# Slots and row gathers ahead of the token scatters, two output weight tiles in the merge stage, and fourteen unused passes ahead of block 0's rows

**Trace summary.** One profiled execution on the slowest core, in us unless ns is written; L12 is line 12 of the kernel. 1 busy time (PEld: TensorE's weight loads), 2 busy tenths in 40 slices (PEclk: granted clock), 3 DMA queues, 4 the chain that ended last, 5 costly groups with the idle time before them and its releaser, 6 DMA issues. The chain is left out here.

```text
span 2109.5 us, 26753 instructions
## 1 busy us (share of the span) xinstructions
PE 1992.9 (94%) x9580; PEld 1612.0 (76%) x9580; DVE 1094.2 (52%) x1264; ACT 879.5 (42%) x1013; POOL 207.3 (10%) x235
## 2 busy tenths in 40 slices
PE   6999999999989999999999999896699999999995
PEld 5999997888868877756666678675588878888874
DVE  5333221111124442146666654456698888889883
ACT  5211112122123332224444442213287777778772
POOL 0000000000000000000000000000422232222221
PEclk9999999999999999989999999997699999999998
DMA  6733435434316656122323224335699999999994
GB/s 136 75 48 42 50 50 57 83 73 86 76 53 160 160 121 152 31 62 62 93 72 83 62 73 166 134 129 199 195 383 384 386 384 380 379 380 382 382 381 145
DMA packets 132000, 356.00 MB, mean 169 GB/s; under 512 B 16737, under 2 KB 75154, under 8 KB 107298
## 3 DMA queue, kind: packets, MB, share of 16 engines
q1 hardware_dynamic: 114530, 301.47, 46.5%
q0 software_dynamic: 17408, 53.70, 9.5%
HBM read 306.04 MB, written 53.29 MB: 170 GB/s over the span
## 5 line engine op out<-in xcount | busy, mean ns | idle before, releaser
L1880 DVE TENSOR_TENSOR ex_wlo<-ex_raw,ex_whi 128x2048 fp32r<-128x2048 f32 x188 | 421.9, 2287 | 68.4 <-ACT ex_whi L1813 68.0
L1813 ACT ACTIVATE ex_whi<-ex_raw 128x2048 fp32r<-128x2048 f32 x186 | 351.1, 1914 | 8.7 <-PE ex_pgate L90 7.3
L332 PE MATMUL cm_o<-h_hi,cm_wlo 128*128 128x342 f32 (+1 forms) x768 | 203.0, 359 | 4.9 <-DVE c_lo L514 4.2
L332 PE MATMUL cm_o<-h_lo,cm_whi 128*128 128x342 f32 (+1 forms) x768 | 201.1, 356 | 0.0
L332 PE MATMUL cm_o<-h_hi,cm_whi 128*128 128x342 f32 (+1 forms) x768 | 200.4, 356 | 0.0
L1076 PE MATMUL at_o<-at_pt,vx 128*128 128x512 f32 (+4 forms) x448 | 180.5, 484 | 0.0
L907 ACT ACTIVATE at_pt<-at_st 128x512 f32<-128x512 f32 (+4 forms) x224 | 101.1, 451 | 189.7 <-PE at_st L1062 148.8
L794 PE MATMUL qk_mm<-qk_wlo,h_hi 128*128 128x512 f32 (+1 forms) x416 | 167.3, 402 | 9.0 <-DVE qk_wlo L677 9.0
L322 DVE TENSOR_TENSOR cm_wlo<-cm_raw,cm_whi 128x1024 fp32r<-128x1024 f32 x48 | 58.6, 1222 | 215.5 <-ACT cm_whi L318 214.4
L795 PE MATMUL qk_mm<-qk_whi,h_lo 128*128 128x512 f32 (+1 forms) x416 | 165.3, 397 | 0.0
L796 PE MATMUL qk_mm<-qk_whi,h_hi 128*128 128x512 f32 (+1 forms) x416 | 164.1, 394 | 0.0
(11 more groups left out here) (304 smaller groups left out, 3653.1 us busy)
## 6 DMA issues: line engine op xcount, KB each, us to landing
ex_raw<-in_w_exp_gate_dram SPq DMA_DIRECT2D x64, 1024.0 KB, 14.1
ex_raw<-in_w_exp_up_dram SPq DMA_DIRECT2D x64, 1024.0 KB, 13.9
ex_raw<-in_w_exp_down_dram SPq DMA_DIRECT2D x64, 1024.0 KB, 14.3
cm_raw<-in_w_in_dram SPq DMA_DIRECT2D x40, 512.0 KB, 8.1
qk_raw<-in_w_in_dram SPq DMA_DIRECT2D x12, 1024.0 KB, 8.5
at_ka<-ka_scratch SPq DMA_DIRECT2D x32, 260.0 KB
qa_scratch<-qk_t POOLq DMA_DIRECT2D x8, 1024.0 KB, 13.3
at_qa<-qa_scratch SPq DMA_DIRECT2D x16, 512.0 KB
```

The costliest lines, as they stand in the source:

```text
L332: last = pe.matmul(out, w[s][:, k, :], y[:, k, c], start=(k == 0 and step == 0), stop=(k == KT - 1 and step == 2))
L1813: act.activation(w_hi[2 * unit + s][:], raw[par][2 * unit + s][:], ACT.Copy).then_inc(whi, 1)
L1880: dve.tensor_tensor(w_lo[par][2 * unit + s][:], raw[par][2 * unit + s][:], f32(high[:]), ALU.subtract).then_inc(wlo, 1)
```

**Old kernel.**

- time, median of 3: 2116.27 us (2114.43 to 2117.39)
- the profiled execution's own time: 2111.2 us
- its span: 2109.5 us
- PE busy: 1992.9 us (94%)
- DVE busy: 1094.2 us (52%)
- ACT busy: 879.5 us (42%)
- POOL busy: 207.3 us (10%)
- HBM traffic over the span: 170 GB/s

**Reference program.**

```python
hn = rms_norm(h, norm1_g[l])
proj = hn @ w_in[l]
b_g, c_g, u, q, k, v, f_logit, ga, gb = jnp.split(proj, split_at, axis=-1)
y_a = short_gated_conv(b_g, c_g, u, conv_w[l]) @ w_conv_out[l]
...
attn = forgetting_attention(q, k, v, f_logit + b_forget[l], q_norm_g[l], k_norm_g[l])
y_b = attn @ w_att_out[l]
y = (jax.nn.sigmoid(ga) * y_a + jax.nn.sigmoid(gb) * y_b) @ w_merge_out[l]
h = h + y
h = h + hierarchical_moe(rms_norm(h, norm2_g[l]), ...)
```

```python
slot_tok = jnp.full((P,), N, jnp.int32).at[dest].set(tok[order])
xs = x_pad[slot_tok].reshape(n_blocks, MOE_BLOCK, D)
def expert_block(args):
    e, xb = args
    h = jax.nn.silu(xb @ w_gate[e]) * (xb @ w_up[e])
    return h @ w_down[e]
```

**Patch.**

- In `conv_merge` TensorE's wait for the convolution's last lower half stands behind the first gate product of each round instead of ahead of all of them.
- In `merge` the first two tiles of w_merge_out are split, and TensorE adds their 24 passes for row tiles 0 and 1 at the stage's end; `residual` then starts these row tiles with the third tile. Their PSUM is shared by both stages.
- In `experts` the weights and destinations are worked out ahead of the expert table, block 1's slots are found ahead of block 0's products, block 1's rows are gathered behind 6 scatters (three of eight token tiles) instead of behind 10, and always with 128 rows; 10 scatters follow instead of 6.
- Fourteen matmul passes whose result nothing reads stand between block 0's slots and its rows.

```diff
@@ -541,10 +541,10 @@
                 pe.wait_ge(evac[2], m + 1)
                 ring.product(pe, 3 * m + 1, 1, hT, thirds_of[1], with_past)
                 ring.product(pe, 3 * m + 2, 2, hT, out_of[2], tokens)
-            pe.wait_ge(conv_lo, KT)
             with pe.Fori(0, KT) as m:
                 pe.wait_ge(evac[0], m + 9)
                 ring.product(pe, 3 * m + 24, 0, hT, out_of[0], tokens)
+                pe.wait_ge(conv_lo, KT)
                 pe.wait_ge(evac[1], m + 9)
                 ring.product(pe, 3 * m + 25, 1, cT, out_of[1], halves)
                 pe.wait_ge(evac[2], 9)
@@ -1103,7 +1103,19 @@
                                 ks=range(KT - 1))
 
 
-def merge(nc, mem, sem, ctx, io, aT, mT, ring, first_out, w_o_quarters):
+EARLY = 2
+
+
+class EarlyOutput:
+
+    def __init__(self, mem, sem):
+        at = ((106496, 110592), (98304, 102400))
+        self.hi = [mem.at(f"rs_ehi{k}", at[k][0], [P, D], F32R) for k in range(EARLY)]
+        self.lo = [mem.at(f"rs_elo{k}", at[k][1], [P, D], F32R) for k in range(EARLY)]
+        self.hi_done, self.lo_done = sem("rs_ehi_done"), sem("rs_elo_done")
+
+
+def merge(nc, mem, sem, ctx, io, aT, mT, ring, first_out, w_o_quarters, w_o_early, py):
     m_hi, m_lo = mT
     base = 65536 + 2 * 4096
     part = [mem.at(f"mg_part{i}", base + 4096 * i, [P, SEQ]) for i in range(2)]
@@ -1147,6 +1159,10 @@
                 for u in range(2):
                     ring.split_hi(act, 2 * i + (u + 2), u, i + 1)
                     merged_hi(2 * i + (u + 1))
+            act.wait_ge(ring.used, KT + 1)
+            act.wait_ge(w_o_quarters[1][0], 16)
+            for k in range(EARLY):
+                act.activation(w_o_early.hi[k][:], w_o_quarters[0][0][:, k, :], ACT.Copy).then_inc(w_o_early.hi_done, 1)
             merged_hi(KT - 1)
 
         @block.vector
@@ -1168,6 +1184,10 @@
                 for u in range(2):
                     ring.split_lo(dve, 2 * i + (u + 2), u)
                     merged_lo(2 * i + (u + 1), 1 - u, i + u)
+            for k in range(EARLY):
+                dve.wait_ge(w_o_early.hi_done, k + 1)
+                dve.tensor_tensor(w_o_early.lo[k][:], w_o_quarters[0][0][:, k, :], f32(w_o_early.hi[k][:]),
+                                  ALU.subtract).then_inc(w_o_early.lo_done, 1)
             merged_lo(KT - 1, 1, KT // 2 - 1)
 
         @block.tensor
@@ -1181,6 +1201,14 @@
             with pe.Fori(1, KT // 2) as i:
                 for u in range(2):
                     both(2 * i + u, u)
+            pe.wait_ge(w_o_early.lo_done, EARLY)
+            pe.wait_ge(lo_done, KT - 1)
+            for k in range(EARLY):
+                for t in range(2):
+                    rows = slice(t * P, (t + 1) * P)
+                    for c in halves:
+                        split3(pe, py[t][:, c], m_hi[:, k, rows], m_lo[:, k, rows], w_o_early.hi[k][:, c],
+                               w_o_early.lo[k][:, c], k == 0, False)
 
 
 GATE, UP, DOWN = 0, 1, 2
...
@@ -1301,6 +1330,7 @@
                          (self.pair[:, :, 0:1], self.iott[:].unsqueeze(2))):
             self.link(dve, dve.tensor_copy(dst, src))
         self.link(dve, dve.memset(self.step128[:, 0:1, 0:1], -1.0))
+        self.link(dve, dve.tensor_scalar(self.next_slot[:], self.slot[:], float(P), None, ALU.add))
         self.link(dve, dve.tensor_scalar(self.pidx128[:], self.pidx[:], float(P), None, ALU.mult))
         self.link(dve, dve.tensor_scalar(self.spare_f[:], self.pidx[:], float(SEQ), None, ALU.add))
         self.link(dve, dve.tensor_scalar(self.minus_spare[:], self.spare_f[:], -1.0, None, ALU.mult))
@@ -1345,7 +1375,7 @@
         link(dve.tensor_tensor(self.dm[:, tiles], self.m2[:], self.m1[:], ALU.subtract))
 
 
-def residual(nc, mem, sem, ctx, io, mT, x2, logits, retired, first_raw, acc_stored, router, first_block):
+def residual(nc, mem, sem, ctx, io, mT, x2, logits, retired, first_raw, acc_stored, router, first_block, py, turn_out):
 
 
     m_hi, m_lo = mT
@@ -1368,8 +1398,7 @@
     fold = mem.at("rs_fold", base + 9536, [2 * NR, NR])
     wr_hi, wr_lo = wr_both[:, :, 0:NR], wr_both[:, :, NR:2 * NR]
     ident = io["ident"]
-    py = [ctx.enter_context(nc.psum_tensor(f"rs_y{i}", [P, D], F32)) for i in range(2)]
-    pT = ctx.enter_context(nc.psum_tensor("rs_T", [P, KT, P], F32))
+    pT = turn_out[:, :].rearrange("p (k q) -> p k q", k=KT)
     pl = ctx.enter_context(nc.psum_tensor("rs_l", [P, BANK], F32))
     names = ("consts_in", "whi", "wlo", "y_done", "x2_done", "squared", "rms", "recip", "xn_done",
              "turned", "t_hi", "t_lo", "logits_mm", "logits_done", "xn_stored", "wr_hi", "wr_lo",
@@ -1563,7 +1592,7 @@
                 pe.matmul(pl[:, P:P + NR], by_part[:], fold[:], start=True, stop=True).then_inc(folded, 1)
 
             first, second = range(KT // 2), range(KT // 2, KT)
-            product((0, 1))
+            product((0, 1), range(EARLY, KT))
             product((2,))
             route(0)
             product((3,), first)
@@ -1594,6 +1623,9 @@
         for c in range(2):
             pool.indirect_dma_start(io["tokens"], bass.IndirectOffsetOnAxis(ap=dest[:, c, t:t + 1], axis=0),
                                     pay[:, c, t, :], None).then_inc(scattered, 16)
+
+
+WARM = 14
 
 
 def experts(nc, mem, sem, ctx, io, logits, dest, pay, table, scattered, acc_stored, router, tiles):
...
@@ -1756,12 +1788,8 @@
 
             def load_x(b, par):
 
-                if not early(b, 2):
-                    gate(pool, x_turned, b - 1, pool_passed)
-                if early(b, 2):
-                    pool.wait_ge(tokens_done, 2)
-                else:
-                    gate(pool, token_in, 16 * b - 16, pool_passed)
+                gate(pool, x_turned, b - 1, pool_passed)
+                gate(pool, token_in, 16 * b - 16, pool_passed)
                 move_rows(pool, b, lambda n: pool.indirect_dma_start(
                     x_sb[par][0:n, :], None, io["xn"],
                     bass.IndirectOffsetOnAxis(ap=slot_in[par][0:n, 0:1], axis=0)).then_inc(x_in, 16))
@@ -1784,13 +1812,15 @@
                         x_sb[0][:], None, io["xn"],
                         bass.IndirectOffsetOnAxis(ap=slot_in[0][:, 0:1], axis=0)).then_inc(x_in, 16)
                     pool.wait_ge(dest_done, 1)
-                    scatter_tokens(pool, io, dest, pay, range(5), scattered)
-                    pool.wait_ge(x_clear, 1)
-                    pool.wait_ge(tab_in, 16)
-                if left:
+                    scatter_tokens(pool, io, dest, pay, range(3), scattered)
+                    pool.wait_ge(tokens_done, 2)
+                    pool.indirect_dma_start(
+                        x_sb[1][:], None, io["xn"],
+                        bass.IndirectOffsetOnAxis(ap=slot_in[1][:, 0:1], axis=0)).then_inc(x_in, 16)
+                elif left:
                     load_x(b + 1, 1 - par)
                 if early(b, 1):
-                    scatter_tokens(pool, io, dest, pay, range(5, NB), scattered)
+                    scatter_tokens(pool, io, dest, pay, range(3, NB), scattered)
                     pool.wait_ge(scattered, 16 * 2 * NB)
                 if left > 1:
                     load_tokens(b + 2, par)
@@ -1944,7 +1974,19 @@
             link(dve.tensor_tensor_scan(bend[:], ones[:, 0:NE], nblk[:], 0.0, ALU.mult, ALU.add))
             link(dve.tensor_tensor(bst[:], bend[:], nblk[:], ALU.subtract))
             link(dve.tensor_scalar(bst128[:], bst[:], float(P), None, ALU.mult))
+            dve.wait_ge(e4_done, 1)
+            link(dve.tensor_reduce(gsum[:], e4[:], AX.X, ALU.add))
+            dve.wait_ge(em_done, 1)
+            link(dve.scalar_tensor_tensor(out=w1[:], in0=em[:], scalar=1.0, in1=gsum[:], op0=ALU.add, op1=ALU.mult))
+            link(dve.reciprocal(weights[:, 0], w1[:]))
+            link(dve.tensor_tensor(weights[:, 1], weights[:, 0], em[:], ALU.mult))
             slot_token(0)
+
+            link(dve.tensor_tensor(pos[:], pos[:], bst128[:].unsqueeze(2).to_broadcast([P, NE, NB]), ALU.add))
+            for c, oh in enumerate((router.oh1, router.oh2)):
+                link(dve.tensor_tensor(hit[:], oh[:], pos[:].rearrange("p e b -> p b e"), ALU.mult))
+                link(dve.tensor_reduce(destf[:, c, :], hit[:], AX.X, ALU.add))
+            dve.tensor_copy(dest[:], destf[:]).then_inc(dest_done, 1)
 
             link(dve.tensor_scalar(lo[:], bst[:], router.pidx[:], None, ALU.is_le))
             link(dve.scalar_tensor_tensor(out=ind[:], in0=bend[:], scalar=router.pidx[:], in1=lo[:],
@@ -1962,28 +2004,14 @@
             link(dve.memset(tabf[:, 1:2], 0.0))
             dve.tensor_copy(tabi[:], tabf[:]).then_inc(tab_done, 1)
 
-            link(dve.tensor_tensor(pos[:], pos[:], bst128[:].unsqueeze(2).to_broadcast([P, NE, NB]), ALU.add))
-            for c, oh in enumerate((router.oh1, router.oh2)):
-                link(dve.tensor_tensor(hit[:], oh[:], pos[:].rearrange("p e b -> p b e"), ALU.mult))
```

(51 more changed lines are left out.)

**Outcome.** The kernel needs nearly the same time, 0.24% less.

| | median | range |
|---|---|---|
| before | 2116.32 us (12 runs) | 2112.09 to 2121.04 |
| changed | 2111.57 us (12 runs) | 2110.25 to 2114.70 |
| ratio | 0.9976 | 95% interval 0.9968 to 0.9984 |

The change made the kernel faster by 4.7 us, by the interval 3.4 to 6.8 us. The forecast was 2101.5 us with a range of 2094 to 2108 us. They are used for where the time goes, and the medians for how much.

A forecast was written before the change was run, and what follows sets the result against it. PE was taken to set the time nearly everywhere, so time taken from its waits should reach the end. Gains of 4.2 + 4.5 + 7 = 15.7 us, less 1 for crowded queues, gave about 2101.5 us, between 2094 and 2108.

The forecast's parts named there:

- the sum of the part ahead of the experts: Ahead of the experts: 4.2 us from the convolution wait plus 4.5 us between merge and residual, 8.7 us together.
- The convolution term: Convolution stage: PE's 4.2 us wait for the last lower half goes, with 48 passes of another product ahead of it.
- The merge term: Between merge and residual: 24 early passes fill the weight wait, giving 3 us plus about 1.5 us of clock, 4.5 us.
- Block 0 and block 1 in the experts: Experts: PE reaches block 1's products 12 us sooner with its clock up, 6 us sooner with it down.
- Block 2's rows: Experts: these rows need every scatter, so their request moves only from 1523.8 to about 1517; 7 us count.
- the 7 us of gain: Experts' share of the forecast gain, limited by the request for block 2's rows.
- The fourteen passes: Experts, between block 0's slots and rows: the unused passes fill idle time and cost nothing.
- its case for a slower time: Experts: low-clock slot passes, block 0 9 us later, queue collisions for blocks 1 and 2; 2121 us, slower 0.02.

**Why the prediction was wrong.**

The measured time is 2111.57 us against 2116.32 us before. The main cause of the small gain is block 2's gathered rows. They depend on all sixteen scatters of the slot list, and the new order did not bring them forward: they were requested at 1523.1 us into the span, before the change at 1523.8. PE (TensorE) ran 18 us ahead through block 0 (block 1's first product at 1505.0 instead of 1523.1) and then stood 14.6 us. With that path shortened by two edits (ten scatters instead of six ahead of the gather of block 1's rows, and block 2's weight loads held until the scatters had landed), the wait fell to 4.6 us and the kernel took 2100.9 us.

**The direction, and the sum of the part ahead of the experts: right, the sum with some luck.** The forecast gave 8.7 us to the convolution wait and the early output tiles. With these two alone the kernel took 2107.3 us against 2117.0, a gain of 9.7 us (by the interval of the ratio 5.5 to 11.2). Its two terms were off in opposite ways.
- The convolution term was 4.2 us, the bare wait. In the trace the next convolution output product started 6.6 us earlier (326.5 instead of 333.1), of which about 5.7 us belong to the edit: the wait, and 1.5 us in which the 48 passes behind it took 12.7 us before and take 11.1 now. That is clock: before, TensorE came out of the wait at the low level and was granted 0.83 over the following 10 us; now it is granted 1.00 there. The other 1.0 us was gained ahead of the place of the wait, where the code is the same, and is spread: in seven traces with this edit the product starts anywhere from 325.8 to 328.4.
- The merge term was 4.5 us, of which 1.5 for a clock that falls less. From the end of the merge's own products to the experts' first matmul (the first rank pass) only 1.9 us were gained (8.3 ahead of it, 10.2 behind it). The remaining wait of 4.9 us brought the clock down all the same: granted 0.64 in the 4.8 us behind it, as passes 0.43 us apart show.

**Block 0 and block 1 in the experts: right, at the lower end.** The forecast had PE reach block 1's products 12 us sooner with the clock up and 6 us with it down, beside what comes from ahead. It was 18.1 us in all, of which 10.2 from ahead, so 7.9 us. Block 1's rows came with no wait, though their request took 27.1 us from the first rank pass instead of the forecast's 24.6 (1497 on the time axis of before). The clock was the feared one: the 32 small matmuls that find block 1's slots took 6.6 us at a granted 0.54 (before 3.6 us at 1.00), so that block 0's first product, seen from the first rank pass, came 7.6 us later than before instead of 5.4.

**Block 2's rows: the step that failed.** The forecast saw that they need every scatter, and put their request at about 1517 even without what the earlier stages gain. So it counted 7 us for the experts. With the 10.2 us from ahead it should have been near 1507; it was 1523.1, 60.9 us behind the first rank pass instead of 44.6. The 1517 come out if the gather of block 1's rows stands at the forecast's 1497, ten scatters follow at 1.28 us each, and then the landing (the wait until the last scatter's data is in HBM) and the read of block 2's slots take what they took before. Against that the 16.3 us have four parts: the gather came 2.5 us later, the ten scatters took 20.4 us instead of 12.8, so 7.6 more, their landing took 2.8 us more and the slot read 3.4. In the totals the 7 us of gain became a loss: the whole change took 4.2 us more than the earlier stages' part alone, and the experts' part alone 2.9 us more than before. Three things lie behind it:
1. GpSimd stood 6.05 us ahead of the gather of block 1's rows, since the new order put only six scatters there. Only 2.5 us of this were not in the forecast's own time for the gather. With ten scatters there the request for block 2's rows came 6.3 us earlier and the kernel took 2106.4 us.
2. The ten scatters behind it came to stand under VectorE's weight splits (the subtractions that give the weights' lower halves) and took 20.4 us instead of 12.8. Before, the last six ran while PE waited for block 1's rows and VectorE had nothing to split. In nine traces of this kernel and its variants 34 of 144 scatters started while a split of 128x2048 elements ran, and these took 1.87 to 2.93 us; the other 110 took 0.96 to 1.07 us. With the splits held back none was slow, and ten took 12.5 us. The Trainium skill states in "SBUF — State Buffer", section "Who interferes with whom", that a VectorE instruction with two SBUF inputs contends with a GpSimd instruction that reads SBUF, that the shared ports are locked exclusively, and that the order of issue decides who waits. On the scatters' side the trace agrees: one that had begun before a split kept its 0.97 us, and one that began inside a split was held to its end (begun at 1498.30 inside the split of 1497.80 to 1500.09, done at 1500.93). On the other side it shows no hold: a split that began at 1501.51, 0.7 us before the end of a scatter, took its usual 2.29 us.
3. The weight loads of the next blocks now ran at the same time. Landing of the last scatters took 5.28 instead of 2.47 us and the slot read 6.8 instead of 3.4. With block 2's loads held until the scatters had landed these were 1.44 and 3.4 us, and the kernel took 2103.9 us. The loads are not the whole story of the landing: with the earlier stages' part alone, so in the old order, it took 5.2 us too, though the DMA engines stood all but empty for the last 3 of them. The Trainium skill says in "DMA: Bandwidth & Descriptors", section "Queues, rings and completion order", that each DMA engine takes turns between the queues that have work, one packet at a time; that fits with small transfers that get longer by a few us when 1 MB loads stand in the other queue, but no run here shows the turns themselves.

Before the change, PE's idle time had kept VectorE idle under the last six scatters, and the DMA engines all but empty while these landed and the slots were read (share 0.03 or less from 1517 to 1524 us). The forecast moved the idle time and kept the durations that went with it. In the trace the new kernel lost 7.0 us up to the turn of block 2's rows (their transposition on PE, which starts their products), counted from the first rank pass, and 2.4 us more up to block 3's, part of it because PE came out of the 14.6 us wait at the low clock (granted 0.50 in the 5 us behind it). Of the 10.2 us from ahead 0.8 us were left at that point. But this is not the price of the new order alone. Started as early, the old order lost 4.8 us up to block 2's turn and 6.4 us up to block 3's, by the trace of the kernel with the earlier stages' part alone. Order against order the loss is 2.2 us at block 2, 3.0 us at block 3, and 2.8 us in the spans. The totals say 4.2 us, and 2.9 us for the experts' part alone, with an interval from 0.03% faster to 0.26% slower. The comparison with the trace of before may exaggerate it, as the profiled execution of before (2111.2 us) was 5 us quicker than the median of its kernel; where it gained these 5 us is open.

**The fourteen passes: right.** They were said to fill idle time and cost nothing. With one pass the kernel took 2110.9 us and with fourteen 2111.6, no difference that the spread allows to tell. They lift the clock for the turns of block 0's rows (1.09 us with fourteen, 1.97 with one), but hardly for the slot passes, ahead of which PE waits 2.7 us: 6.6 us with fourteen, 7.0 us with one.

**The range: too narrow.** It reached to 2108. The forecast named the collision of rows and weights in the queues as its case for a slower time, but let it count only if block 1's products also came late. It struck though block 1 came early. The 2121 us that it named for this case ask for a loss of 13 us against the gain of 8.7, more than the 9 it gave; measured were 4.2 or 2.9 us.

What stays open: how the 14.6 us of waiting split exactly between the three causes. The edits overlap, since any of them also moves the weight loads and splits, and an earlier request need not bring the rows as much earlier: the gather of block 2's rows took 3.8 to 10.6 us in the seven traces in which PE waited for it, 5.4 in the changed kernel and 10.4 in the fastest one.

**What to carry to other kernels.**

When work is pulled forward into an idle stretch, follow the next dependency behind it to its end, and don't reuse the durations that were measured while the other engines stood still: short indirect transfers cost 0.97 us of GpSimd in the quiet and up to 2.9 us under VectorE's two-input subtractions, and a 1 KB read 3.4 or 6.8 us. A gain on one item of a queue is paid by those behind it, so order the queue by when each result is needed, and fill the time in which it would stand. Small bookkeeping transfers that a whole pipeline waits for should go out ahead of bulk loads that aren't yet needed: holding back 4 MB of loads until the scatters had landed made this kernel 7.7 us faster.

**What the runs showed of the hardware.**

- An indirect scatter of GpSimd with 128 pairs takes 0.96 to 1.07 us of its engine, and 1.87 to 2.93 us if it begins while VectorE subtracts two 128x2048 tiles in SBUF; a DMA share of 0.14 instead of 1.02 (1495 to 1510) changed nothing in this.
- Landing of the last scatters took from 1.44 us (loads held) to 6.98 us (ten scatters first), the 1 KB slot read 3.4 to 3.6 us in five traces and 6.8 to 7.2 us in four, and the gather of block 2's rows (4 KB each) 3.8 to 10.6 us, all with the same bytes.
- 32 passes with two output columns took 3.6 us at a granted clock of 1.00 and 7.0 us at 0.50.
